# Order of the projections, three split places for four, and fourteen landing places for twelve in a decoder trunk

**Profiler page.** One profiled execution on the slowest core, in us unless ns is written; L12 is line 12 of the kernel. 1 busy time (PEld: TensorE's weight loads), 2 busy tenths in 40 slices (PEclk: granted clock), 3 DMA queues, 4 the chain that ended last, 5 costly groups with the idle time before them and its releaser, 6 DMA issues.

```text
span 321.1 us, 3802 instructions; the slowest of 8 cores (313.7 to 321.1 us)
## 1 busy us (share of the span) xinstructions
PE 279.2 (87%) x1244; PEld 159.3 (50%) x1244; DVE 109.0 (34%) x149; ACT 114.8 (36%) x171; POOL 52.6 (16%) x65
## 2 busy tenths in 40 slices
PE   0399999999988799999799999998769999966673
PEld 0388848858765367776358864325223333311110
DVE  0596778549787740102407501121231000000002
ACT  1880659940526243414794057160011121000001
POOL 2147502025232701140400001200000000000000
PEclk9998899999999599999979999889799999999999
DMA  6999969119503777000699959999999999999991
GB/s 141 335 338 339 326 199 291 67 46 285 192 2 96 215 241 235 1 2 0 176 321 303 339 168 290 325 349 348 342 314 319 330 337 349 340 301 325 344 356 43
DMA packets 21763, 77.61 MB, mean 242 GB/s; under 512 B 2672, under 2 KB 2928, under 8 KB 21744
## 3 DMA queue, kind: packets, MB, share of 16 engines
q1 hardware_dynamic: 21744, 77.37, 74.8%
HBM read 77.10 MB, written 0.26 MB: 241 GB/s over the span
## 4 chain that ended last, share of the span: by engine, by line
PE 62%; DMA 14%; DVE 9%; issue 5%; ACT 4%; SPq 4%; DVEq 1%; ACTq 0%
PE pown L1107 20%; PE pacc L1084 10%; PE pacc L1086 9%; PE pacc L1085 9%; DMA raw<-in_wu 8%; DMA arena<-in_wu 6%; SPq L358 4%; PE pown L1142 2%; PE pacc L1219 1%; ACT whi L501 1%; PE pside L1232 1%; PE pacc L1208 1%; PE pc L1124 1%; PE pown L1097 1%; PE pside L1179 1%
## 5 line engine op out<-in xcount | busy, mean ns | idle before, releaser
L1084 PE MATMUL pacc<-hhi,whi 128*128 128x512 f32 x96 | 40.5, 422 | 13.0 <-DVE wlo L784 13.0
L1086 PE MATMUL pacc<-hhi,wlo 128*128 128x512 f32 x96 | 38.9, 405 | 0.0
L1085 PE MATMUL pacc<-hlo,whi 128*128 128x512 f32 x96 | 38.8, 405 | 0.0
L1084 PEld LDWEIGHTS pacc<-hhi,whi 128*128 128x128 f32 x96 | 19.1, 199 | 18.6 <-issue 15.0
L389 POOL TENSOR_TENSOR wlo<-raw,whi 128x1024 fp32r<-128x1024 f32 x9 | 21.4, 2380 | 36.1 <-ACT whi L501 36.1
L1084 PE MATMUL pacc<-whi,hhi 128*128 128x512 f32 x64 | 25.7, 401 | 0.0
L501 ACT ACTIVATE whi<-raw 128x1024 fp32r<-128x1024 f32 x19 | 20.0, 1050 | 15.4 <-DMA raw<-in_wu 13.3
L1085 PE MATMUL pacc<-wlo,hhi 128*128 128x512 f32 x64 | 25.0, 390 | 0.0
L1086 PE MATMUL pacc<-whi,hlo 128*128 128x512 f32 x64 | 25.0, 390 | 0.0
L1051 DVE TENSOR_TENSOR arena<-pacc,gains 128x512 f32<-128x512 f32 x1 | 0.7, 692 | 70.9 <-ACT arena L760 70.9
L784 DVE TENSOR_TENSOR wlo<-raw,whi 128x1024 fp32r<-128x1024 f32 x10 | 13.4, 1340 | 26.8 <-ACT whi L501 26.8
(11 more groups left out here) (214 smaller groups left out, 396.9 us busy)
## 6 DMA issues: line engine op xcount, KB each, us to landing
raw<-in_wu SPq DMA_DIRECT2D x74, 512.0 KB, 12.2
arena<-in_wu SPq DMA_DIRECT2D x35, 512.0 KB, 19.0
late<-in_wu SPq DMA_DIRECT2D x30, 512.0 KB, 17.9
arena<-in_xt SPq DMA_DIRECT2D x4, 512.0 KB, 9.9
gains<-in_gains SPq DMA_DIRECT2D x1, 768.0 KB, 14.2
arena<-in_rgw SPq DMA_DIRECT2D x1, 512.0 KB, 12.5
gates<-in_wu SPq DMA_DIRECT2D x1, 512.0 KB, 18.8
x_tok<-in_xo SPq DMA_DIRECT2D x1, 256.0 KB, 12.5
```

The lines of the kernel that those rows point to most:

```text
L1084: mm(pacc[:, j], left[0], right[0], start=(k == 0), stop=False)
L1085: mm(pacc[:, j], left[0], right[1], start=False, stop=False)
L1086: last = mm(pacc[:, j], left[1], right[0], start=False, stop=(k == KT - 1))
```

**Old kernel.**

| | before |
|---|---|
| time, median of 3 runs | 321.8 us |
| the profiled execution: its time, its span | 322.74 us, 321.1 us |
| spans of the 8 cores | 313.7 to 321.1 us |
| busy: PE, ACT, DVE, POOL | 279.2, 114.8, 109.0, 52.6 us |
| moved by DMA, mean over the span | 77.61 MB, 242 GB/s |
| chain that ended last: PE, DMA, DVE | 62%, 14%, 9% |
| PE waits for units of the MLP (raw, arena, late) | 5.4, 4.7, 0.6 us |
| PE in the chain, gate b's second half, behind V | 186.75 us, for 3.58 us |
| last transfer in the chain: start, duration | 296.93 us, 17.84 us |

**Computes.**

```python
h = rms_norm(x, ln_gains[0])                         # 512 tokens, 1024 wide
rg_x, sb_q, sb_k, sb_v, hg_q, hg_f, hg_i, hg_g, gate_a, gate_b, gate_c = split(h @ w_in)   # 8 x 512, 3 x 1024
y_a = rg_lru(causal_depthwise_conv(rg_x), ...)       # linear recurrence over all tokens
y_b = stick_breaking_attention(sb_q, sb_k, sb_v)     # 8 heads x 64
y_c = hgrn2_branch(hg_q, hg_f, hg_i, hg_g, ...)      # recurrence with a 128 x 128 state, 4 heads
merged = sum(sigmoid(gate_b) * (y_b @ w_branch[b]) for b in (a, b, c))
x = x + rms_norm(merged @ w_out)
x = x + rms_norm(relu(rms_norm(x) @ w_up) ** 2 @ w_down)
```

**Patch.** The change moves K behind g and both halves of gate b, directly ahead of V, and the branches run in the order 2, 0, 1 (c, a, b). RING goes from 4 to 3, and the 2 x 4 KB per partition of it go to raw, which has 13 places for 11 (with one more in the arena 14 for 12); the join at V's end has 12 places for 14. A split is made at most NEAR = 10 units ahead. The sum of squares of x is made one slot later, and the square root behind it with it. g's silu reads PSUM directly, at V's second unit; o's normalisation (S_ON) moves from g's slot to V's first unit, the transposes of o (S_YC) to V's second. The softplus halves and gate sigmoids are moved to fit the new order. The diff, cut:

```diff
-         ("own", 1, 4), ("gate", (0, 1), 4), ("full", 2, 4), ("own", 7, 4), ("gate", (1, 0), 4), ("full", 3, 4),
-         ("gate", (1, 1), 4), ("gate", (2, 0), 4), ("gate", (2, 1), 4)]
-        + [("br", b, 4) for b in (0, 2, 1)]
+         ("own", 1, 4), ("gate", (0, 1), 4), ("own", 7, 4), ("gate", (1, 0), 4), ("gate", (1, 1), 4),
+         ("full", 2, 4), ("full", 3, 4), ("gate", (2, 0), 4), ("gate", (2, 1), 4)]
+        + [("br", b, 4) for b in (2, 0, 1)]
...
-S_MEAN = 2
+S_MEAN = 3
...
-S_CONV = [S_I + 2, S_I + 3, S_SQ + 1, S_K]
+S_CONV = [S_I + 2, S_I + 3, S_SQ + 1, S_SQ + 2]
...
-S_ON = S_G
-S_YC = S_V
+S_ON = S_V
+S_YC = S_V + 1
...
-S_Z = S_GATE[3]
-S_SP = [S_GATE[4], S_GATE[5]]
+S_Z = S_GATE[4]
+S_SP = S_GATE[5]
...
-WARM = 3
-RING = 4
-RAW_OWN = 11
+NEAR = 10
+RING = 3
+RAW_OWN = 13
 RAW = RAW_OWN + 1
-RAW_HG, RAW_LATE, RAW_X, RAW_M = 6, 14, 6, 2
+RAW_HG, RAW_LATE, RAW_X, RAW_M = 6, 12, 6, 2
...
-        return min(NF, sum(1 for U in FULL_UNITS if U < SLOTS[q][2]) + RING)
+        return min(sum(1 for U in FULL_UNITS if U < SLOTS[q][2] + NEAR),
+                   sum(1 for U in FULL_UNITS if U < SLOTS[q][2]) + RING)
...
-            tables(SQRT_SET)
+            tables(EXP_LN_SET)
...
-                    if k % 2 == 0:
+                    if k % 2 == 0 and q < RING:
                         split_hi(q)
...
-                if s == S_G + 1:
+                if s == S_YC:
                     i = OWN_INDEX[S_G]
+                    tables(SILU_SET)
                     act.wait_ge(comb_done, i + 1)
-                    mark(a_.activation(g_sb, pc_half(i), ACT.Copy), pc_act)
-                if s == S_YC:
-                    tables(SILU_SET)
-                    act.wait_ge(pc_act, OWN_INDEX[S_G] + 1)
-                    mark(a_.activation(g_sb, g_sb, ACT.Silu), g_ready)
+                    act.wait_ge(rg_gate, 8)
+                    mark(a_.activation(g_sb, pc_half(i), ACT.Silu), pc_act)
...
             copy_gate(2)
+            softplus(1)
+            tables(SIGMOID_SET)
+            act.wait_ge(gate_copied, 3)
+            mark(a_.activation(gates[:, 2], gates[:, 2], ACT.Sigmoid), gate_ready)
             tables(EXP_LN_SET)
             act.wait_ge(suf_done, 1)
...
-            tables(SIGMOID_SET)
-            act.wait_ge(gate_copied, 3)
-            mark(a_.activation(gates[:, 1:3], gates[:, 1:3], ACT.Sigmoid), gate_ready)
...
-            branch(0, 0, (ya_ready, 1), att_suffix)
-            branch(1, 2, (yc_ready, 1))
+            branch(0, 2, (yc_ready, 1))
+            branch(1, 0, (ya_ready, 1), att_suffix)
             att_out()
             branch(2, 1, (yb_ready, 2))
```

More of the change, by code:

```diff
@@ L85 @@
 S_GATE = [FIRST_SLOT["gate", (i // 2, i % 2)] for i in range(6)]
-S_TAIL = FIRST_SLOT["br", 0]
+S_TAIL = FIRST_SLOT["br", 2]
 U_BR = [SLOTS[FIRST_SLOT["br", b]][2] for b in range(3)]
@@ L164, in trunk @@
         raw = sb("raw", [P, RAW_OWN, 1024])
-        late = sb("late", [P, 16, 1024])
-        late_at = nc.sbuf_base - 65536
+        late = sb("late", [P, 2 * RING + 8, 1024])
+        late_at = nc.sbuf_base - 4096 * (2 * RING + 8)
         def split_area(name, shape, at_byte):
@@ L171, in trunk @@
         whi = split_area("whi", [P, RING, 1024], 0)
-        wlo = split_area("wlo", [P, RING, 1024], 16384)
-        hhi = split_area("hhi", [P, KT, S], 32768)
-        hlo = split_area("hlo", [P, KT, S], 49152)
+        wlo = split_area("wlo", [P, RING, 1024], 4096 * RING)
+        hhi = split_area("hhi", [P, KT, S], 8192 * RING)
+        hlo = split_area("hlo", [P, KT, S], 8192 * RING + 16384)
         hown = sb("hown", [P, KT, OWN])
@@ L303, in trunk @@
             sem(n) for n in ("kd_t", "kdt_copied", "kv_done", "st_ready", "o_done", "o_read"))
-        on_a, o_normed, oc_t, g_ready, yc_ready = (
-            sem(n) for n in ("on_a", "o_normed", "oc_t", "g_ready", "yc_ready"))
+        on_a, o_normed, oc_t, yc_ready = (
+            sem(n) for n in ("on_a", "o_normed", "oc_t", "yc_ready"))
         z_done, sp_ln, sp_ready, sp_masked, summed, suf_done, w_exp, w_ready, av_done, yb_ready = (
@@ L441, in _ @@
                         g.tensor_tensor(*k_first, ALU.mult).then_inc(lev_ke, 1)
-                if s == S_SP[1]:
-                    pool.wait_ge(sp_ready, 2)
-                    g.tensor_tensor(sum123, stick[:, 1], sum23, ALU.add).then_inc(summed, 1)
                 for F in split_units(s):
@@ L455, in _ @@
                     g.memset(f_t[:, :, PREV:S], 0.0).then_inc(own_bk, 1)
-                if s == S_SP[0]:
+                if s == S_SP:
                     pool.wait_ge(sp_ready, 1)
@@ L468, in _ @@
                     g.tensor_tensor(rg_u[:, j], rg_u[:, j], rg_xc[:, j], ALU.mult).then_inc(rg_ix, 1)
+            pool.wait_ge(sp_ready, 2)
+            g.tensor_tensor(sum123, stick[:, 1], sum23, ALU.add).then_inc(summed, 1)
             pool.wait_ge(w_exp, 1)
@@ L513, in _, with root_mean_squares @@
                     mark(a_.activation(xsq[:, k], xin[:, k], ACT.Square), sq_done)
[L515 to L518, removed]
+            def root_mean_squares():
+                tables(SQRT_SET)
+                act.wait_ge(const_ready, 1)
+                act.wait_ge(ms_done, 1)
+                mark(a_.activation(rstd_row, pside[:], ACT.Sqrt, scale=1.0 / D, bias=epsb[:]), rs_ready)
+                mark(a_.activation(rstd_tok[:], pown[:, 1, 0:5], ACT.Sqrt, scale=1.0 / D, bias=epsb[:]), rs_ready)
             def read_full(s):
@@ L606, in _ @@
                     forget_softplus(1)
-                if s in S_SP:
-                    softplus(S_SP.index(s))
+                if s == S_SP:
+                    softplus(0)
                 for F in split_units(s):
                     split_hi(F)
+                if s == S_MEAN:
+                    root_mean_squares()
                 if s == 2:
@@ L715, in _ @@
                     tables(SIGMOID_SET)
-                    act.wait_ge(gate_copied, 1)
-                    mark(a_.activation(gates[:, 0], gates[:, 0], ACT.Sigmoid), gate_ready)
+                    act.wait_ge(gate_copied, 2)
+                    mark(a_.activation(gates[:, 0:2], gates[:, 0:2], ACT.Sigmoid), gate_ready)
                 if s == S_YA:
@@ L788, in _ @@
             dve.wait_ge(par_in, 16)
-            todo = list(range(RING))
             def add_square(k):
@@ L801, in _ @@
                 if k % 2 == 0:
-                    split_lo(todo.pop(0))
+                    if k // 2 < RING:
+                        split_lo(k // 2)
                 elif k >= 3:
@@ L813, in _ @@
                                  ALU.mult), own_ready)
-            dve.wait_ge(rs_ready, 2)
-            mark(v.reciprocal(rstd_tok[:], rstd_tok[:]), rstd_ready)
-            mark(v.reciprocal(rstd_row, rstd_row), rstd_ready)
             step(v.memset(rg_xp[:, :, 0:3], 0.0))
@@ L867, in merge_branch @@
                 bank = (1, 0, 1)[n_merged]
-                dve.wait_ge(gate_ready, 2 if b else 1)
+                dve.wait_ge(gate_ready, 2 if b == 2 else 1)
                 dve.wait_ge(unit_used, U_BR[b] + 4)
@@ L885, in _ @@
             for s in range(S_TAIL):
-                if s == S_F + 3:
-                    read_full(s)
                 if s and SLOTS[s - 1][:2] == ("full", W_SK) and SLOTS[s - 1][4] == 3:
@@ L910, in _ @@
                         mark(v.tensor_tensor(*q_second, ALU.mult), lev_qe)
-                if s in S_SP:
-                    softplus_rest(S_SP.index(s))
+                if s == S_SP:
+                    softplus_rest(0)
                 for F in split_units(s):
                     split_lo(F)
+                if s == S_MEAN:
+                    dve.wait_ge(rs_ready, 2)
+                    mark(v.reciprocal(rstd_tok[:], rstd_tok[:]), rstd_ready)
+                    mark(v.reciprocal(rstd_row, rstd_row), rstd_ready)
+                    read_full(S_F + 3)
                 if s == 4:
@@ L1016, in _ @@
                     dve.wait_ge(oc_t, 1)
-                    dve.wait_ge(g_ready, 1)
+                    dve.wait_ge(pc_act, OWN_INDEX[S_G] + 1)
                     mark(v.scalar_tensor_tensor(y_own[:, 2].rearrange("p k n -> p (k n)"), pside[:, 0:256], hgain, g_sb,
@@ L1024, in root_inverse @@
                 mark(v.reciprocal(rstd[i], rs[i]), mlp_rstd if i == 1 else dve_step)
-            merge_branch(0, 0)
-            dve.wait_ge(z_done, 1)
+            softplus_rest(1)
             dve.wait_ge(gains_got, 16)
@@ L1031, in _ @@
             step(v.tensor_tensor(x_g2, x_tok[:], gains[:, 1], ALU.mult))
-            merge_branch(1, 2)
+            dve.wait_ge(suf_done, 1)
+            merge_branch(0, 2)
+            merge_branch(1, 0)
             merge_branch(2, 1)
@@ L1138, in rg_product @@
                     pe.wait_ge(rgw_in, 16)
-                    pe.wait_ge(gate_copied, 1)
+                    pe.wait_ge(gate_copied, 2)
                 else:
@@ L1280, in _ @@
                         elif b == 1:
-                            pe.wait_ge(rg_sig, 8)
```

(3 more changed lines are left out.)

**Effect.** Run time went up by 1.9%.

The changed kernel takes 327.96 us (median of 4 runs, 326.85 to 330.62) where the kernel before took 321.84 us beside it: 1.0192 times as long, 95% interval 1.0151 to 1.0233. The forecast was 318.5 us. Executions in which the cores of one die ran longer at a lower clock are left out of the ratios and of the times named for the experiments. The traced execution has a span of 325.4 us, and its cores 320.0 to 325.4 us (before 313.7 to 321.1 us).

What follows compares the result with a forecast made beforehand. Transfers were taken to set the end: -9.8 for six fewer units, -2 restart, +9 for V's later end, about -0.5 for steadier rate, near -3.3 us; 318.5 us expected, range 312.5 to 324.5.

Steps and rivals of the forecast that it cites:

- The forecast's frame: Where the change acts, transfers set the end; from the slice at 156 us on, the DMA engines are nearly full.
- way to slower: Wait for o's normalisation delays its place opening and V's end by 6 us more: 324 us; slower given 0.26.
- V's end was to come 9 us later: At V: gate b's half 3.6, K's banks 3, wait for o 4, less 1.6 at g: 9 us later.
- TensorE's wait for the normalisation of o: Halfway through V's second unit TensorE meets the late normalisation's result; 4 us of idle.
- one table load of ScalarE, the exponentials, the square and the product: Before o's normalisation at V's first unit: table load, four 0.71 us exponentials, 1.9 us square, 2.3 us DVE product.
- Six fewer units behind V's end were to give 9.8 us: After V's end 72 units remain, six fewer, at 1.64 us each with the restart: 9.8 us less.
- an unbroken stream 2.5 us more: Around V's end: some 2 us of restart saved if the stream hardly stops, about 0.5 for steadier rate.
- gate b's second half 3.6: Gate b's second half now precedes V: 3.6 us later, moved, not added.
- the wait for K's banks 3: V's first matmul waits until DVE has read K's four banks, 4 x 0.68 us plus handover: 3 us.
- 1.6 at g: About 1.6 us come back where the table load ahead of g's copy leaves.

**Why the prediction was wrong.**

The forecast was 318.5 us, 3.3 us faster; measured was 6.1 us slower. The main cause is the place of one small op in VectorE's order: the normalisation of o, an output of the HGRN2 branch, ran late, and with that op alone moved ahead the kernel took 0.9971 times the time of before instead of 1.0192. The forecast's frame held: from the projection V on, the stream of weights sets the end (the last unit landed 7.0 us later, medians of the cores), and V's end, its last matmul, opens the next twelve landing places. What failed were two terms of the sum, and a connection that it priced only in its way to slower.

1. *V's end was to come 9 us later.* It came 15.0 us later (median of the cores). This is the step that turned the sign, and within it the main cause of the loss: TensorE's wait for the normalisation of o, put at 4 us, took 7.3 us in the trace (5.7 to 7.3 us over the cores), and V as a whole lasted 9 to 10 us longer. VectorE's order put the normalisation behind the recurrence's product; its input was there at 170.4 us, and it ran at 181.3 us. With that one block moved ahead, V's end fell back from 198.5 to 190.9 us, and the last landing from 317.3 to 309.9 us.

2. *Why 7.3 and not 4.* The forecast counted one table load of ScalarE, the exponentials, the square and the product ahead of the normalisation. It left out the second table load, as the square root needs one and the exponentials after it another (168.8 and 170.4 us, 1.28 us each), and an op that takes 0.2 us in the kernel before: the first-token multiply of 128 x 32 elements took 2.09 us, beside GpSimd's subtraction for a weight split, whose 3.51 us (2.37 us for the same op at 162.5 us) end 0.1 us before it. The kernel before has 0.22 us for the same op with GpSimd idle. The Trainium skill's page "SBUF — State Buffer", section "SBUF: two separate sides", states that GpSimd and a VectorE op with two inputs in SBUF take a shared port pair as an exclusive lock, so that the one that comes second waits out the other's whole instruction; the two ends in this trace, 180.91 and 180.98 us, agree. On the table loads the Trainium skill's page "ScalarE: Activation LUTs", section "What ACT_TABLE_LOAD costs", states about 1283 ns for the load itself, and this trace agrees with 1,283.

3. *The clock was not counted.* Behind the 7.3 us of idle the granted clock of the slice from 179 to 187 us is 0.5, the lower level (1.2 of 2.4 GHz), and V's matmuls follow one another every 0.43 us until 186.6 us, then every 0.23 us. Nine of them at 0.2 us more are 1.8 us.

4. *Six fewer units behind V's end were to give 9.8 us, and an unbroken stream 2.5 us more.* From V's end to the last landing the time fell by 9.3 us, 3.0 us less than the two together. The six units came as forecast, and the transfers no longer stopped at V's end: in the 4 us about it they ran at 283 GB/s for 126 before (medians of the cores). Two things stood against it. At V's end 72.7 units' worth of bytes were still to come instead of 72, an estimate from the traces' rates, as the nine units ahead had gone out only at 182.8 us; and the mean rate from there to the last landing did not rise (322.5 GB/s for 323). Why the rate stayed is not shown. The queue's wait of 32.5 us for the six places that the transposes of o free lies ahead of V's end and is no part of this.

5. *That the late normalisation delays two openings.* It holds back the six landing places behind the transposes of o, and through TensorE's idle time V's end with its twelve. The forecast's sum priced only the idle time. Each of the two was tried late by itself. With the normalisation on time and the six places held back to 181 us, the kernel took 327 to 328 us, with before at 322.9 beside it; with four of the places opened early and the normalisation late, 328 to 329.5 us, with before at 323.7. Either one late keeps more than half of the loss. Places late, the units for them are still under way at V's end, and the next queue behind them; V's end late, the units sent early are in long before it, and the transfers stop there (0 to 78 GB/s within 2 us of it on the eight cores). That is why opening places early bought nothing while V's end was late.

6. *V's first matmul was to come 5.0 us later (gate b's second half 3.6, the wait for K's banks 3, less 1.6 at g).* It came 5.5 us later, but partly by luck. The wait for K's banks, with K directly ahead of V, was 2.1 us, and on four of the eight cores V's first unit then ran at the lower clock for some 3.6 us (0.43 us from one matmul to the next for 0.23), which costs 1.6 us where nothing else waits (V 24.3 us for 22.7 with the normalisation ahead); why on these cores and not on the others is not shown. The 1.6 us wait at g left as forecast. Not foreseen were 5.2 us of wait for i's first split, which the smaller ring alone shows as well (with it the old order took 1.0046 times the time of before), and 1.1 to 3.0 us at F's reading, which the chain of waits leads back to the later sums (not tried alone). So i ended 6.5 us later; the stretch from there to V became 1.5 us shorter with gate b's second half in it, because waits that the forecast did not count had gone.

The way to slower that the forecast named, the normalisation delaying its places and V's end by 6 us more, at 324 us, was the mechanism, and its 6 us are what V's end had on top (15.0 for 9). That the measured time is 4 us above it lies in the main with the stream behind V's end, which gave 3.0 us less than the sum had.

**What to carry to other kernels.**

When work is reordered, read each engine's program order from the slot where a wait moves to: an op whose input is ready can stand behind ten microseconds of another chain's waits on the same engine, and here that order, not the volume of work, cost 2.2% of the time, some 7 us. Where loads are issued in one order, list all the waits for places in front of them and when each ends; a forecast that prices one must say when the other ends, since units moved ahead of one only wait at the next. An engine that waits for a small late op pays it more than once: its own idle time, its clock after it, and every buffer that comes free behind it.

**What the runs showed of the hardware that was not expected.**

A VectorE op of 128 x 32 elements took 2.09 to 2.17 us in all six traces in which GpSimd's subtraction of 128 x 1024 elements ran beside it (the changed kernel and the five experiments, on every core), and 0.22 us in the kernel before, on every core; GpSimd's op took 3.32 to 3.57 us then, and 2.34 to 2.40 us when it ran alone there. After the same wait of 2.1 us for K's banks, V's first unit ran at the lower clock on four of eight cores of the changed kernel (granted clock 0.50 on core 0 from 168.5 to 171.6 us) and at the higher one on the others (1.00 on core 7 from 167.4 to 170.4 us). Four early loads, issued 20 to 26 us sooner, changed the last landing by 1.1 us or less (medians of the cores), because the same stream stopped again at V's end.
